# Hybrid decoder trunk on 8 cores: the key/value product from high and low parts, and the norm of x on ScalarE

## What was changed

The 320-column product takes its operands as float32r pairs, a high part and the rest: high times high, high times low, low times high. ScalarE writes the high parts (of the weights once, of each half block of `hT`), GpSimd subtracts them from the whole to make the low parts. They stand in memory that is free at the time (that of the causal mask, a ring slot, `hits_short`, `short_low`, `decay_twice`, `scores`, `area_l`). From tile 6 on (`ON_ACT`), ScalarE normalises x in place with scale = rstd and bias = shift, and GpSimd makes shift = -mean * rstd. GpSimd builds the causal mask after the last key/value product.

```diff
 CHOICE = 4
+ON_ACT = 3 * R
 S5_AT = 3
...
         vals = sb("vals", [P, TILES, P])
-        scores = sb("scores", [P, 3072])
-        ring = sb("ring", [P, RING, CH])
+        scores, scores_parts = sb_pair("scores", [P, 3072])
+        ring, ring_parts = sb_pair("ring", [P, RING, CH])
         own_hT = sb("own_hT", [P, KT, OWN])
...
         hits_long = sb("hits_long", [P, WIDTH[1]], f16)
-        hits = [sb("hits_short", [P, WIDTH[0]], f16), hits_long]
+        with nc.sbuf_tensor("hits_short", [P, WIDTH[0]], f16) as hits_short:
+            pass
+        hits_short_parts = sb("hits_short_parts", [P, WIDTH[0] // 2], f32r)
+        hits = [hits_short, hits_long]
...
         pad_neg, pad_big = sb("pad_neg", [P, 8]), sb("pad_big", [P, 8])
+        shift = sb("shift", [P, 4])
         stats, mv = sb("stats", [P, 4, 2, 6]), sb("mv", [P, 4, 2])
...
         key_i, cand_i, drop_i = (sb(n, [P, 1], i32) for n in ("key_i", "cand_i", "drop_i"))
-        causal = sb("causal", [P, WIDTH[0]])
-        short_low = sb("short_low", [P, WIDTH[0]])
-        decay_twice = sb("decay_twice", [P, 1024])
+        causal, causal_parts = sb_pair("causal", [P, WIDTH[0]])
+        short_low, short_low_parts = sb_pair("short_low", [P, WIDTH[0]])
+        decay_twice, decay_twice_parts = sb_pair("decay_twice", [P, 1024])
         short_beta, short_sum, short_sign = (sb(n, [P, 2 * HALF_BITS]) for n in ("short_beta", "short_sum", "short_sign"))
...
         w_kv_t = area_d[:, 0:2560].rearrange("p (k n) -> p k n", k=KT)
+        kv_halves = [(0, causal_parts[:, 0:960]), (960, ring_parts[:, NRAW % RING, 0:960]),
+                     (1920, hits_short_parts[:, 0:KV_N]), (2240, area_d_parts[:, 6400:6400 + KV_N])]
+        kv_high_at = [dst[:, KV_N * i:KV_N * (i + 1)] for _, dst in kv_halves for i in range(dst.shape[1] // KV_N)]
+        kv_low_at = [area_d_parts[:, KV_N * i:KV_N * (i + 1)] for i in range(KT)]
+        h_halves = [area_a[:, 1024 * i:1024 * (i + 1)] for i in range(4)]
+        h_high_at = [area_l_parts[:, 1024 * i:1024 * (i + 1)] for i in range(4)]
+        h_low_at = [short_low_parts[:, :], decay_twice_parts[:, :], scores_parts[:, 0:1024], scores_parts[:, 1024:2048]]
         w_qi_t = area_l[:, 0:KT * QI_N].rearrange("p (k n) -> p k n", k=KT)
...
         pool_setup, dve_setup, act_setup = sem("pool_setup"), sem("dve_setup"), sem("act_setup")
+        shift_done, normed_act = sem("shift_done"), sem("normed_act")
         stats_done, aggr_done, rstd_done, normed = sem("stats_done"), sem("aggr_done"), sem("rstd_done"), sem("normed")
         h_turned, h_taken = sem("h_turned"), sem("h_taken")
+        kv_high, kv_low, h_high, h_low = sem("kv_high"), sem("kv_low"), sem("h_high"), sem("h_low")
         turned, turn_free = sem("turned"), [sem("turn_free0"), sem("turn_free1")]
...
+
+            def norm_tile(n):
+
+                col = slice(n % 4, n % 4 + 1)
+                pool.wait_ge(aggr_done, n + 1)
+                if n >= ON_ACT + 4:
+                    pool.wait_ge(normed_act, n - 4 - ON_ACT + 1)
+                norm(n, col)
+                if n >= ON_ACT:
+                    pool.wait_ge(rstd_done, 2 * n + 2)
+                    pool.tensor_scalar(shift[:, col], mv[:, n % 4, 0:1], rstd[:, col], -1.0, ALU.mult, ALU.mult
+                                       ).then_inc(shift_done, 1)
+
+            def low_weights():
+
+                for i, (at, high) in enumerate(kv_halves):
+                    pool.wait_ge(kv_high, i + 1)
+                    n = high.shape[1]
+                    pool.tensor_tensor(area_d_parts[:, at:at + n], area_d[:, at:at + n], high.bitcast(f32), ALU.subtract
+                                       ).then_inc(kv_low, 1)
+
+            def low_block(b):
+
+                for i in (0, 1):
+                    at = 2 * (b % 2) + i
+                    pool.wait_ge(h_high, 2 * b + i + 1)
+                    pool.tensor_tensor(h_low_at[at], h_halves[at], h_high_at[at].bitcast(f32), ALU.subtract
+                                       ).then_inc(h_low, 1)
+
+            for n in range(R * 2):
+                norm_tile(n)
+            low_weights()
+            for n in range(R * 2, R * 3):
+                norm_tile(n)
+            low_block(0)
+            for b in range(NB):
+                if b + 2 < NB:
+                    for n in (R * (b + 3), R * (b + 3) + 1):
+                        norm_tile(n)
+                if b + 1 < NB:
+                    low_block(b + 1)
+
+            pool.wait_ge(kv_ready, TILES)
             pool.memset(causal[:, :], 0.0).then_inc(mask_ready, 1)
...
-
-            for n in range(GT):
-                pool.wait_ge(aggr_done, n + 1)
-                norm(n, slice(n % 4, n % 4 + 1))
...
+            def norm_block(b):
+
+                for n in (R * (b + 1), R * (b + 1) + 1):
+                    act.wait_ge(shift_done, n - ON_ACT + 1)
+                    act.activation(x_tile[n % 4], x_tile[n % 4], ACT.Identity, scale=rstd[:, n % 4:n % 4 + 1],
+                                   bias=shift[:, n % 4:n % 4 + 1]).then_inc(normed_act, 1)
+
...
                         normed_turn(("h", 0, k), hT[0], 2 * k, 0)
+                    if k % 2:
+                        at = 2 * (b % 2) + k // 2
+                        if b == 0 and k == 1:
+                            act.wait_ge(qi_ready, 2 * R)
+                        act.wait_ge(*h_consumed(b, k - 1))
+                        act.wait_ge(*h_consumed(b, k))
+                        act.activation(h_high_at[at], h_halves[at], ACT.Copy).then_inc(h_high, 1)
...
+            act.wait_ge(kv_loaded, 16)
+            for at, high_part in kv_halves:
+                act.activation(high_part, area_d[:, at:at + high_part.shape[1]], ACT.Copy).then_inc(kv_high, 1)
             h_block(0)
...
                     h_block(b + 1)
+                if b + 2 < NB:
+                    norm_block(b + 2)
                 for g in (2 * b, 2 * b + 1):
...
                 for n in tiles:
+                    if n >= ON_ACT + 4:
+                        dve.wait_ge(shift_done, n - 4 - ON_ACT + 1)
                     tile_aggr(n, n + 1)
+                if min(tiles) >= ON_ACT:
+                    return
                 for n in tiles:
...
                 first = R * (b + 1)
-                pe.wait_ge(normed, first + 2)
+                if first < ON_ACT:
+                    pe.wait_ge(normed, first + 2)
+                else:
+                    pe.wait_ge(normed_act, first + 2 - ON_ACT)
                 for k in range(4):
...
-            pe.wait_ge(kv_loaded, 16)
+            pe.wait_ge(kv_low, len(kv_halves))
...
                     block_turn(b + 1)
-                for k in (2, 3):
-                    pe.wait_ge(*h_consumed(b, k))
+                pe.wait_ge(h_low, 2 * b + 2)
                 for g in (2 * b, 2 * b + 1):
...
                     for k in range(KT):
-                        at = (g % 2) * P
-                        ins = whole(bank[g % 2][:, 0:320], hT[b % 2][:, k, at:at + P], w_kv_t[:, k, :], k == 0, k == KT - 1)
+                        half, at = 2 * (b % 2) + k // 4, OWN * (k % 4) + P * (g % 2)
+                        _, ins = product(bank[g % 2][:, 0:KV_N], [t[half][:, at:at + P] for t in (h_high_at, h_low_at)],
+                                         [t[k] for t in (kv_high_at, kv_low_at)], k == 0, k == KT - 1)
                     ins.then_inc(kv_ready, 1)
...
-            pe.wait_ge(normed, GT + 4)
+            pe.wait_ge(normed, ON_ACT + 4)
             for k in range(4):
...
```

## What the kernel has to compute

```
def reference(x, p, positions, ...):
    h = layer_norm(x, ln_emb_g, ln_emb_b)                  # x: (1, 2048, 1024) float32
    proj = h @ w_in[0]
    u_s5, x_rg, g_rg, q, k, v, qi, ki, wi = split(proj)
    y_s5 = s5_mixer(u_s5, ...)                             # diagonal state space, scanned over the rows
    y_rg = rglru_mixer(x_rg, g_rg, ...)                    # conv(4), gated recurrence
    y_at = dsa_mixer(q, k, v, qi, ki, wi, positions)       # an indexer picks 256 keys per query; k, ki are rotated
    mix = concatenate([y_s5, y_rg, y_at]) @ w_out[0]
    h = layer_norm(ALPHA * h + mix, ln1_g, ln1_b)
    g_ff, u_ff = split(h @ ffn_w_up[0])
    ffn = (silu(g_ff) * u_ff) @ ffn_w_down[0]
    ple = sigmoid(h @ ple_w_gate[0]) * (p[0] @ ple_w_proj[0])
    return layer_norm(ALPHA * h + ffn + ple, ln2_g, ln2_b)
```

## Where the time went without the edit

| | |
|---|---|
| median of 3 runs | 777.16 us (774.85 to 793.4) |
| profiled execution | 780.63 us, span of its slowest core 778.8 us |
| TensorE busy | 692.6 us (89%) |
| VectorE busy | 464.1 us (60%) |
| ScalarE busy | 377.8 us (49%) |
| GpSimd busy | 364.3 us (47%) |
| chain that ended last | TensorE 64%, VectorE 13%, GpSimd 11%, ScalarE 5% |
| mean granted TensorE clock | 0.893 (core 1) |

### Profiler output for the unedited kernel

How to read it: one execution, slowest core, us unless ns; L and a number is a source line. 1 busy time by engine, 2 the same in 40 slices (tenths; PEclk the granted TensorE clock), 3 DMA queues, 4 the chain that set the end, 5 groups by cost and what they waited for, 6 DMA issues and landing times.

```text
span 778.8 us, 9127 instructions; the slowest of 8 cores (771.1 to 778.8 us)
## 1 busy us (share of the span) xinstructions
PE 692.6 (89%) x3236; PEld 549.9 (71%) x3236; DVE 464.1 (60%) x842; ACT 377.8 (49%) x668; POOL 364.3 (47%) x339
## 2 busy tenths in 40 slices
PE   3998998899989999998387898789799999999994
PEld 2655765667868888886265676677677888888883
DVE  5866688878998669999778776424412111111114
ACT  3132423316765888886363345633644334443441
POOL 3111121100014577889704333514357688888883
PEclk9887887788878888999579999999999999999998
DMA  8834453153001111110402000158445455555501
GB/s 268 308 109 109 156 164 113 55 162 109 0 1 55 54 55 55 55 55 15 94 1 81 1 1 1 39 141 285 165 136 185 145 189 189 189 186 192 189 27 55
DMA packets 22493, 85.46 MB, mean 110 GB/s; under 512 B 2608, under 2 KB 5040, under 8 KB 19760
## 3 DMA queue, kind: packets, MB, share of 16 engines
q1 hardware_dynamic: 22448, 84.88, 33.8%
HBM read 73.33 MB, written 9.44 MB: 106 GB/s over the span
## 4 chain that ended last, share of the span: by engine, by line
PE 64%; DVE 13%; POOL 11%; ACT 5%; issue 4%; DMA 2%; POOLq 0%; SPq 0%; DVEq 0%; ACTq 0%
PE bank L1603 26%; PE bank L1594 9%; PE bank L1596 9%; PE bank L1595 9%; PE bank L1569 5%; PE bank L1690 3%; POOL area_d L559 2%; PE bank L1743 2%; DVE stats L1017 2%; POOL rstd L508 1%; DMA scores<-in_p_own 1%; POOL area_l_parts L668 1%; POOL area_d L581 1%; POOL decay_twice L609 1%; ACT area_b L915 1%
## 5 line engine op out<-in xcount | busy, mean ns | idle before, releaser
L1603 PE MATMUL bank<-area_a,area_b 128*128 128x256 f32 x512 | 126.7, 413 | 0.0
L1603 PEld LDWEIGHTS bank<-area_a,area_b 128*128 128x128 f32 x512 | 107.0, 210 | 17.2
L668 POOL TENSOR_TENSOR area_l_parts<-area_b,area_l_parts 128x1024 fp32r<-128x1024 f32 x36 | 85.5, 2400 | 31.6 <-ACT area_l_parts L906 31.6
L668 POOL TENSOR_TENSOR area_l_parts<-area_c,area_l_parts 128x1024 fp32r<-128x1024 f32 x34 | 81.7, 2430 | 21.4 <-ACT area_l_parts L906 21.4
L1603 PE MATMUL bank<-area_d,area_a 128*128 128x320 f32 x256 | 87.4, 505 | 0.0
L1594 PE MATMUL bank<-area_l_parts,keys_parts 128*128 128x512 f32 x208 | 83.0, 399 | 4.0 <-DVE area_l_parts L1436 2.6
L1596 PE MATMUL bank<-area_l_parts,keys_parts 128*128 128x512 f32 x208 | 81.6, 392 | 0.0
L1595 PE MATMUL bank<-area_l_parts,keys_parts 128*128 128x512 f32 x208 | 81.6, 392 | 0.0
L1278 DVE TENSOR_SCALAR_CACHE_REDUCE hits_long<-scores,cand_i 128x2048 f16<-128x2048 f32 x31 | 72.7, 2346 | 1.0
L1603 PEld LDWEIGHTS bank<-area_d,area_a 128*128 128x128 f32 x256 | 56.2, 225 | 24.2 <-issue 0.6
L1523 DVE SCALAR_TENSOR_TENSOR area_d<-area_d,bank 128x256 f32<-128x256 f32 x22 | 9.3, 421 | 101.1 <-ACT area_d L991 101.0
(11 more groups left out here) (316 smaller groups left out, 1489.9 us busy)
## 6 DMA issues: line engine op xcount, KB each, us to landing
area_b<-in_ffn_w_up SPq DMA_DIRECT2D x22, 512.0 KB, 3.6
area_c<-in_ffn_w_up SPq DMA_DIRECT2D x22, 512.0 KB, 3.5
area_b<-in_x_seq SPq DMA_DIRECT2D x16, 512.0 KB, 8.2
h_spill<-area_a SPq DMA_DIRECT2D x8, 1024.0 KB, 6.0
area_a<-h_spill SPq DMA_DIRECT2D x8, 1024.0 KB, 5.8
area_b<-in_ffn_w_down SPq DMA_DIRECT2D x12, 512.0 KB, 3.2
area_c<-in_ffn_w_down SPq DMA_DIRECT2D x10, 512.0 KB, 3.4
ring<-in_w_out SPq DMA_DIRECT2D x8, 512.0 KB, 5.2
```

Source lines behind the costliest of these rows:

```text
L668: pool.tensor_tensor(low, ring_of(m)[0], high.bitcast(f32), ALU.subtract).then_inc(split_low, 1)
L1603: return pe.matmul(dst, left, right, start=start, stop=stop)
```

## Forecast, written ahead of the run

From about 60 to 180 us TensorE and VectorE take turns setting the pace, most of it VectorE's. 777.2 us less 17.6 off VectorE (TensorE losing about the same) plus 3 given back made about 763 us, range 755 to 773.

## Timing with the edit

The kernel now needs 1.7% more time.

The changed kernel took 788.39 us (median of 4 runs, 785.34 to 791.78) beside 776.0 us for the kernel before on the same chip: a ratio of 1.0169, 95% interval 1.0111 to 1.0227. Some executions, of any kernel, run at a lower clock on one half of the chip; the ratios here leave them out. The forecast was 763 us, faster. The profiled execution took 791.78 us, the span of its slowest core 790.0 us. The busy times are those of the slowest core, core 1 before and core 4 after.

What follows compares the result with a forecast made beforehand.

Steps and rivals of the forecast that it cites:

- 17.6 us leave VectorE: Key/value projection, 60 to 180 us: twelve 0.81 us passes (9.8 us) and 7.8 us of waiting for rstd leave VectorE.
- TensorE needs 4.2 us a tile instead of 5.25: Key/value projection: split products at an estimated 0.52 us instead of 0.66 save TensorE about 17 us over sixteen tiles.
- GpSimd's two subtractions of 2.4 us a block fit in; neither engine is full: Key/value blocks: GpSimd gets two 2.4 us subtractions and the shift, about 8 us a block with its norms; not full.
- the give-back for everything: Changed stage: about 3 us returned for late low parts, the weights' split before the first tile and TensorE's idling.
- ScalarE's passes fit into the 12 us of a block: Each block: two high-part passes of about 1.05 us and two for the norm, on top of some 5.3 us, fit.
- TensorE will idle and drop its clock: Before some transposes of the projection stage TensorE idles 3 to 5 us and its clock drops; part of the 3 us.
- The strongest way to the other side: Subtractions beside busy VectorE take twice 2.4 us, products wait; eight 15 us blocks, about 780 us. Slower by over 2%: 0.04.
- The weights' split: Set-up: the weights must be split before the first tile; one of the reasons for giving back about 3 us.

## Review

### Why the prediction was wrong

The main cause of the 12 us lost: GpSimd's new subtractions stop VectorE. While GpSimd subtracts operands that lie in SBUF, a VectorE instruction with two operands in SBUF, and the norm's pass, stand still until it is done. Up to the first product of the indexer, which ends the changed stage, VectorE was busy 136.6 us before and 146.2 after, though twelve norms (9.8 us) had left it; with the subtractions left out it was 127.3 us. So they lengthened its work by about 19 us on the core read: the keys' sums by 7.9 us (16.8 instead of 8.9), the four norms left on it by 2.0, two S5 products by 4.1, and the set-up's small instructions beside the weights' split by about 5. With the subtractions left out the indexer started at 172.1 us (on another chip) instead of 191.7 and the kernel took 789.37 us beside 791.98 before (ratio 0.9965, where the change has 1.0169). On one chip, with the subtractions done but neither multiplied nor waited for by TensorE, it started at 191.1 us; with memsets of like length in their place, waited for as before, at 176.0. So it is GpSimd's reads; its lateness and TensorE's wait are at most a few us of the 19.

The Trainium skill says it in "SBUF — State Buffer", section "Who interferes with whom": "A DVE instruction with two SBUF inputs contends with a GpSimd instruction that reads SBUF, not with one that only writes it". The trace agrees: 0.17 us became 2.18 behind a subtraction, sums with one operand in PSUM kept their 0.56 us, and the memsets left the key's sum at 0.59. The same section of the Trainium skill counts tensor_scalar among what can contend. The trace agrees: the norm, a tensor_scalar with one wide SBUF operand, took 1.70 us on average instead of 0.81 where all sixteen were kept on VectorE beside the subtractions.

Point by point:

- "17.6 us leave VectorE" (12 norm passes of 0.81 us and 7.8 us of waiting for GpSimd's rstd), all of it counted as gain. The passes did leave, and the wait for rstd fell from 10.5 to 2.6 us. But VectorE got 17.3 us of waiting for ScalarE, 3.3 us at a time: in ScalarE's order the norm of the next pair stands ahead of the high key part that VectorE needs next. ScalarE in its turn waits for GpSimd's shift (24.9 us in five waits), which waits for VectorE's statistics. The norm's move alone, with the plain product, came to a ratio of 1.0004 (0.9987 to 1.0021). Moving it behind the high key part of a block's first tile cut the wait to 6.7 us, brought the indexer from 191.7 to 187.3 us, and left the ratio at 1.0162. This step failed, but it explains a missing gain, not the loss: with the subtractions left out the 17.3 us of waiting were still there, and the loss was gone.
- "TensorE needs 4.2 us a tile instead of 5.25." The twenty-four products from parts took 4.04 us where the plain product took 5.25, both at a granted clock of 0.81. Right, and lost in the change, since VectorE set the pace. Where GpSimd subtracts nothing it can be seen: on one chip, with the norm on ScalarE in both, the indexer started at 172.1 us with the products from parts and at 176.3 with the plain one (ratios 0.9965 and 1.0004).
- "GpSimd's two subtractions of 2.4 us a block fit in; neither engine is full." Their lengths were right (4.66 us for a pair). The step that failed, and the one that made the kernel slower, is the view that an engine with room costs others nothing: what the subtractions do to VectorE is no term of the sum. It measured about 19 us of longer VectorE instructions, and leaving the subtractions out moved the stage's end by 19.6 us, where the give-back for everything was 3 us.
- "ScalarE's passes fit into the 12 us of a block." Eight blocks in the 120 us of the stage are 15 us each, as the forecast itself says further down, so ScalarE had even more room. The wait for it came from the order in its queue, not from its load.
- "TensorE will idle and drop its clock." Between 60 and 180 us six of the eight cores were granted 0.70 to 0.72 instead of 0.78 or 0.79 before, the other two 0.79 and 0.80. All eight reached the indexer within 2 us, so this cost nothing there that shows.
- "The strongest way to the other side: subtractions stretched to twice their length by a busy VectorE." The partners were right and the direction was wrong: the subtractions took 2.33 to 2.79 us on core 4, and VectorE stretched. On core 1 TensorE's products waited 0.4 us for low parts in the whole stage.
- The weights' split was taken as something to be done before the first tile. It fell into VectorE's set-up, a chain of 0.17 us instructions, and a norm behind it stretched from 0.81 to 2.82 us beside the first block's subtractions. The transposes of block 1 began 8 us later (62.3 to 64.2 us instead of 54.1 to 56.3), which is most of the loss at the indexer. The experiments bear it out: on core 1 they began at 54.8 us with the subtractions left out, at 56.3 with memsets in their place, and at 63.1 with the subtractions done but not waited for. From there to the indexer it took 124.7 us before, 127.8 in the change and 117.3 without the subtractions.

The product from parts alone, with the norm on VectorE, had a ratio of 1.0317. The two halves of the change therefore don't add up: the norm's move is worth nothing beside the plain product and about 1.5% beside the split one, where it takes twelve passes out of the subtractions' way.

What stays open: why the kernel without the subtractions gained only 0.35%, though its indexer starts 9 us earlier than in the trace of the kernel before. The stage's time does reach the end when kernels are compared on one chip: beside the kernel without the subtractions (medians over the eight cores of one traced execution each), the plain product starts the indexer 5.4 us later and ends 5.0 us later, the norm later in ScalarE's queue 15.1 and 15.1 us, the norm back on VectorE 28.2 and 26.9 us. But the kernel before was traced on another chip, where it takes 776.0 us instead of 791.98, and in an execution of 780.63 us. How much of the 9 us belongs to the chip or to that execution, and how much is lost later in the kernel, no run here shows.

### What to carry to other kernels

Before work is put on GpSimd because it has room, look at what VectorE runs beside it: here a GpSimd subtraction with its operands in SBUF stopped VectorE's two-operand SBUF work until it was done (0.17 us became 2.18), so a microsecond moved there can cost up to one on the engine that was to be relieved. Let such a subtraction run while VectorE reads PSUM or waits, and keep it away from chains of tiny set-up instructions. When a pass is moved to an engine further down the chain, look at what stands behind it in that engine's queue: if the old owner needs it next, the pass has become a wait.

### What was not expected

- An instruction of 8 columns took as long as the GpSimd subtraction it started behind: 2.18 us instead of 0.17. The four parts of the weights' split (2.23, 2.21, 0.86 and 0.86 us) held up four of them in a row.
- The cores of the change spread wider, 770.8 to 790.0 us instead of 771.1 to 778.8, though all reach the indexer within 2 us. The granted clock differs: between 240 and 300 us and between 300 and 360 us core 4, the slowest, was granted 0.96 and 0.81, core 7, the fastest, 1.00 in both; before, both had 0.81 and 0.99. (1.00 is 2.4 GHz; 0.81 lies between that and the lower level of 1.2.) Why the cores differ was not looked into.
